# Gate sigmoids as tanh of half the input, and a later place for the SSM, the convolution and the pooling among a trunk's matmuls

### What does this kernel compute?

```python
for i in range(DEPTH):                       # 4 layers, D_MODEL 1024, MIX_W 256
    h = rmsnorm(x, norm1_g[i])
    proj = h @ w_in[i]                       # 1792 mixer columns, then 4 x 1024 gate columns
    ya = pool_mixer(...)                     # trailing means over 2/4/8/16 positions, group matmul, scale
    yb = ssm_mixer(...)                      # S5 scan, gelu, then z * sigmoid(z @ w_glu + b_glu)
    yc = shortconv_mixer(...)                # bg * conv3(cg * hx)
    yd = conformer_mixer(...)                # a * sigmoid(b), causal conv31, LayerNorm, silu
    gates = sigmoid(proj[..., OFF_GATE:] + b_gate[i])
    merged = sum_k gates[k] * (branches[k] @ w_branch[i, k])
    x = x + merged @ w_out[i]
    g, up = split(rmsnorm(x, norm2_g[i]) @ w_ffn_in[i])
    x = x + (silu(g) * up) @ w_ffn_out[i]
return rmsnorm(x, final_g), states
```

### Which lines change?

The gates' and the glu's Sigmoid becomes `Tanh` with scale 0.5; the bias rows are halved once, VectorE uses (tanh + 1) * y, and the missing factor 0.5 is put in at branch 1's sum (its glu has a second one) and at the residual add. The SSM starts 8 units later in each layer, the convolution follows it (units 64 to 83 in layers 1 to 3, 70 to 89 in layer 0, where it was 58 to 75), the pooling follows the convolution (83 or 89 on, where it was 77 on). The first ten gates use banks 0 to 3 only. P1 and P2 become rings of 8 groups, away from MG's memory, and CFM is loaded after `sch`'s weights instead of after `cfa`'s. The conformer's own `cfb` stays a Sigmoid.

```diff
-                out.append(("gate", k, j, bi, 2 * (pair % 3)))
+                out.append(("gate", k, j, bi, 2 * (pair % 2 if pair < 10 else (pair + 1) % 3)))
...
 def at_S(g, l):
-    return 20 + 2 * g if l else 34 + 5 * g // 4
+    return 28 + 2 * g if l else 42 + 3 * g // 2
...
-def at_conv(g):
-    return 58 + g
+def at_conv(g, l):
+    return at_Y(15, l) + 1 + g
-def at_pool(g):
-    return 77 + g
+def at_pool(g, l):
+    return at_conv(19, l) + g
...
-    P1 = PR
-    EXT = A.alloc([2, 10 * NCH], BF16, at=mg0); P2 = A.alloc([NG, NCH], BF16, at=mg0)
+    P1 = A.alloc([8, NPC], BF16, at=x0 + 2 * HW); P2 = A.alloc([8, NPC], BF16, at=x0 + 2 * HW + 1024)
+    h0b = A.alloc([NG, NS], BF16, at=x0 + 2 * HW + 2048)
+    EXT = A.alloc([2, 10 * NCH], BF16, at=mg0)
...
             def pooling(l):
-                yield 77
+                yield at_conv(18, l)
                 for q in range(4):
                     pe.wait_ge(*at("pr%d" % q, l))
-                pe.wait_ge(*at("act", ("cv", l, 15)))
...
                 for i in range(8):
-                    yield 79 + i
+                    yield at_conv(21, l) + 3 * i // 2
                     act.wait_ge(*at("dve", ("ln", l, i)))
...
-                        copy(sg[:, sgi % 3, 0:n], ps, AF.Sigmoid, bias=bias).then_inc(*up("act", free))
+                        copy(sg[:, sgi % 3, 0:n], ps, AF.Tanh, scale=0.5, bias=bias).then_inc(*up("act", free))
...
                         elif gate_i == 10:
+                            dve.wait_ge(*at("pe", ("ln", l, 15)))
+                            settle()
+                        elif gate_i == 25:
                             dve.wait_ge(*at("act", ("silu", l, 7)))
...
-                            dve.tensor_tensor(out=mg, in0=sg[:, sgi % 3, 0:n], in1=pb, op=ALU.mult).then_inc(*up("dve", ("free", l, t)))
+                            dve.scalar_tensor_tensor(out=mg, in0=sg[:, sgi % 3, 0:n], scalar=1.0, in1=pb, op0=ALU.add, op1=ALU.mult).then_inc(*up("dve", ("free", l, t)))
...
+                            if a == 1:
+                                ins = dve.scalar_tensor_tensor(out=mg, in0=tm[:, gate_i % 2, 0:n], scalar=0.5, in1=mg, op0=ALU.mult, op1=ALU.add)
...
+                    if st[0] == "n2":
+                        ins = dve.scalar_tensor_tensor(out=xv, in0=pv, scalar=0.5, in1=xv, op0=ALU.mult, op1=ALU.add)
...
-                if key[0] == "cfa":
+                if key[0] == "sch":
                     l = key[1]
...
                     load(CFM.rearrange("p g s n -> p (g s n)"), cfm_d[l], "cfm", l)
```

More of the change, by code:

```diff
@@ L122, in when @@
     return {"dt": -6, "e0": -6, "e1": -6, "mag": -6, "sin": -6, "e2": -6, "k0": -5, "k1": -5, "w2": 12, "V0": 0, "V1": 0,
-            "B": 1 + 9 * i // 4, "G": 1 + 9 * i // 4, "toe": 3 + 9 * i // 4, "SB": 3 + 9 * i // 4, "Y1": 3 + 9 * i // 4, "phi": 18,
-            "t": 19 + i, "n": 20 + i, "tab": 20 + i}[what]
+            "B": 2 + 3 * i, "G": 2 + 3 * i, "toe": 5 + 3 * i, "SB": 5 + 3 * i, "Y1": 5 + 3 * i, "phi": 26,
+            "t": 27 + i, "n": 28 + i, "tab": 28 + i}[what]
 class Arena:
@@ L319, in program @@
     ybr = (PN, UN, BG, VN)
-    P1 = PR
-    EXT = A.alloc([2, 10 * NCH], BF16, at=mg0); P2 = A.alloc([NG, NCH], BF16, at=mg0)
+    P1 = A.alloc([8, NPC], BF16, at=x0 + 2 * HW); P2 = A.alloc([8, NPC], BF16, at=x0 + 2 * HW + 1024)
+    h0b = A.alloc([NG, NS], BF16, at=x0 + 2 * HW + 2048)
+    EXT = A.alloc([2, 10 * NCH], BF16, at=mg0)
     cm0 = mg0 + 2 * 5 * NCH
     CFM = A.alloc([NG, 5, 128], BF16, at=cm0)
-    tl = A.alloc([2, 2, NCH], F32, at=cm0); mu = A.alloc([NCH], F32, at=cm0 + 1088); rs = A.alloc([NCH], F32, at=cm0 + 1360)
-    vt = A.alloc([NCH], F32, at=cm0 + 1632)
+    ln0 = cm0 + 3200
+    tl = A.alloc([2, 2, NCH], F32, at=ln0); mu = A.alloc([NCH], F32, at=ln0 + 1088); rs = A.alloc([NCH], F32, at=ln0 + 1360)
+    vt = A.alloc([NCH], F32, at=ln0 + 1632)
     st_o = cm0 + NG * 320
@@ L465, in ssm_out @@
                     pe.matmul(ps[:, 0:NCH], lhsT=Y1[:, g, :], rhs=UR[:, g, :], start=True, stop=False)
-                    pe.matmul(ps[:, 0:NCH], lhsT=W1[:, g, :], rhs=P1[:, g, :], start=False, stop=False)
-                    pe.matmul(ps[:, 0:NPC], lhsT=W2[:, g, :], rhs=P2[:, g, 0:NPC], start=False, stop=True).then_inc(*up("pe", ("Y", l, g)))
+                    pe.matmul(ps[:, 0:NPC], lhsT=W1[:, g, :], rhs=P1[:, g % 8, :], start=False, stop=False)
+                    pe.matmul(ps[:, NPC:NCH], lhsT=W1[:, g, :], rhs=h0b[:, g, :], start=False, stop=False)
+                    pe.matmul(ps[:, 0:NPC], lhsT=W2[:, g, :], rhs=P2[:, g % 8, :], start=False, stop=True).then_inc(*up("pe", ("Y", l, g)))
                 yield at_Y(15, l) + 1
@@ L470, in ssm_out @@
                 pe.wait_ge(*at("act", ("z", l, 14)))
-                pe.matmul(PS[:, 6, 0:NG], lhsT=identF, rhs=pend[:, 0, :], start=True, stop=False)
-                pe.matmul(PS[:, 6, 0:NG], lhsT=swapF, rhs=pend[:, 1, :], start=False, stop=True).then_inc(*up("pe", ("hend", l)))
+                pe.matmul(PS[:, 6, 480:480 + NG], lhsT=identF, rhs=pend[:, 0, :], start=True, stop=False)
+                pe.matmul(PS[:, 6, 480:480 + NG], lhsT=swapF, rhs=pend[:, 1, :], start=False, stop=True).then_inc(*up("pe", ("hend", l)))
             def conv(l):
                 for g in range(NG + 2):
-                    yield at_conv(g)
+                    yield at_conv(g, l)
                     if g < NG:
@@ L509, in pooling @@
                 for g in range(NG):
-                    yield at_pool(g)
+                    yield at_pool(g, l)
                     ps = PS[:, 6 + g % 2, :]
@@ L538, in mixers @@
                         pe.wait_ge(*at("act", ("po", l, 15)))
-                    if t == FIRST["gate", 2] + 2:
+                    if t == FIRST["gate", 2] + 10:
                         pe.wait_ge(*at("dve", ("spc", l)))
@@ L780, in ssm_out @@
                     act.wait_ge(*at("so_hp", l - 1))
-                copy(hep, PS[:, 6, 0:NG]).then_inc(*up("act", ("hend", l)))
+                copy(hep, PS[:, 6, 480:480 + NG]).then_inc(*up("act", ("hend", l)))
             def conv(l):
                 for g in range(NG):
-                    yield at_conv(g)
+                    yield at_conv(g, l)
                     act.wait_ge(*at("pe", ("cv", l, g)))
@@ L792, in conv @@
                     copy(sqc[:, g % 2, :], PS[:, 4 + g % 2, 0:NCH], AF.Square).then_inc(*up("act", ("cv", l, g)))
-                yield 76
+                yield at_conv(18, l)
                 act.wait_ge(*at("pe", ("ln", l, 15)))
                 copy(mu, PS[:, 6, 0:NCH], scale=1.0 / C).then_inc(*up("act", ("mu", l)))
-                yield 77
+                yield at_conv(19, l)
                 act.wait_ge(*at("dve", ("var", l)))
@@ L1070, in head @@
                 side(-5)
+                half = parT[:, 0:L4 * NPAR].rearrange("p (l n) -> p l n", l=L4)[:, :, 16:PSC_ROW]
+                ts(("half", 0), half, half, 0.5, None, ALU.mult)
                 for p, bi in enumerate(ORDER):
@@ L1090, in ssm @@
                 dve.memset(P2[:, :, 0:1], 0.0)
-                dve.tensor_copy(out=P1[:, :, NPC:NCH], in_=h0s[:, 0]).then_inc(*up("dve", ("P0", l)))
+                dve.tensor_copy(out=h0b, in_=h0s[:, 0]).then_inc(*up("dve", ("P0", l)))
                 def factors(g):
                     tb, Tg = tabr[:, g % 3], Tb[:, g % 2, :]
-                    dve.tensor_tensor(out=P1[:, g, 1:NPC], in0=tb[:, 0, 0:NPC - 1], in1=Tg[:, 0:NPC - 1], op=ALU.mult)
+                    if g >= 8:
+                        dve.wait_ge(*at("pe", ("Y", l, g - 8)))
+                    dve.tensor_tensor(out=P1[:, g % 8, 1:NPC], in0=tb[:, 0, 0:NPC - 1], in1=Tg[:, 0:NPC - 1], op=ALU.mult)
                     dve.tensor_copy(out=gend[:, g:g + 1], in_=Tg[:, NPC - 1:NPC])
                     dve.tensor_copy(out=endt[:, :, g:g + 1], in_=tb[:, :, NPC - 1:NPC])
-                    dve.tensor_tensor(out=P2[:, g, 1:NPC], in0=tb[:, 1, 0:NPC - 1], in1=Tg[:, 0:NPC - 1], op=ALU.mult).then_inc(*up("dve", ("P", l, g)))
+                    dve.tensor_tensor(out=P2[:, g % 8, 1:NPC], in0=tb[:, 1, 0:NPC - 1], in1=Tg[:, 0:NPC - 1], op=ALU.mult).then_inc(*up("dve", ("P", l, g)))
                 for g in range(NG):
@@ L1138, in conv @@
                 for i in range(8):
-                    yield 78 + i
+                    yield at_conv(20, l) + 3 * i // 2
                     if i >= 2:
@@ L1168, in mixers @@
                                 dve.wait_ge(*at("act", ("free", l, LAST["scc"])))
-                                dve.wait_ge(*at("pe", ("Y", l, 15)))
                                 settle()
@@ L1181, in mixers @@
                             dve.wait_ge(*at("pe", ("mm", l, t + 1)))
-                        dve.tensor_tensor(out=UN[:, a, c0:c0 + n], in0=sg[:, sgi % 3, 0:n], in1=UN[:, a, c0:c0 + n], op=ALU.mult).then_inc(
```

(24 more changed lines are left out.)

### Where does the old version spend its time?

The page is one execution under the profiler, slowest core; times in us unless marked ns, Lnnn a source line. Parts: engine busy times, 40 slices in busy tenths (PEclk is TensorE's granted clock), DMA queues, the critical chain, the costliest instruction groups (busy, mean ns, idle before and its releaser), DMA issues.

```text
span 4364.8 us, 66394 instructions; the slowest of 8 cores (4349.8 to 4364.8 us)
## 1 busy us (share of the span) xinstructions
PE 4093.2 (94%) x22504; PEld 2007.9 (46%) x22504; DVE 2059.0 (47%) x3944; ACT 1384.1 (32%) x2486; POOL 236.4 (5%) x417
## 2 busy tenths in 40 slices
PE   5689999999988999999989899999998899999998
PEld 2344444444444444444445444444444444444443
DVE  6535663532443665353255366544335446633234
ACT  4353332121325333212134533312123533320103
POOL 2000001000000000100000000010000000000000
PEclk8899999999999999999999999999999999999999
DMA  8523222231651322223264313122227232222222
GB/s 195 120 52 75 61 50 44 41 74 31 146 113 40 80 57 51 44 44 66 38 161 88 91 32 77 35 44 54 56 68 165 52 90 51 51 44 34 34 37 90
DMA packets 130791, 303.06 MB, mean 69 GB/s; under 512 B 15136, under 2 KB 74272, under 8 KB 125280
## 3 DMA queue, kind: packets, MB, share of 16 engines
q0 software_dynamic: 45648, 148.66, 21.0%
q1 hardware_dynamic: 82656, 123.43, 9.3%
q10 hardware_dynamic: 2160, 26.74, 1.6%
HBM read 364.20 MB, written 56.27 MB: 96 GB/s over the span
## 4 chain that ended last, share of the span: by engine, by line
PE 84%; DVE 4%; ACT 3%; issue 3%; SPq 3%; DMA 2%; DVEq 0%; ACTq 0%
PE ps L654 29%; PE ps L560 21%; PE ps L675 11%; PE ps L620 9%; PE ps L564 5%; PE ps L598 5%; SPq L1335 3%; ACT arena L705 2%; DMA arena<-tabs 2%; ACT L705 2%; DVE arena L1060 2%; PE ps L417 1%; PE ps L488 1%; DVE arena L929 1%; DMA arena<-prepc 1%
## 5 line engine op out<-in xcount | busy, mean ns | idle before, releaser
L654 PE MATMUL ps<-arena 128*128 128x512 bf16 (+1 forms) x7040 | 1300.4, 348 | 17.1 <-DVE arena L1250 12.0
L560 PE MATMUL ps<-arena 128*128 128x512 bf16 (+1 forms) x5120 | 1061.4, 352 | 9.4 <-DVE arena L1176 7.4
L705 ACT ACTIVATE arena<-ps 128x512 f32<-128x512 f32 (+6 forms) x968 | 442.7, 480 | 1740.0 <-PE ps L654 1186.6
L654 PEld LDWEIGHTS ps<-arena 128*128 128x128 bf16 x7040 | 629.3, 98 | 683.5 <-issue 25.3
L1250 DVE TENSOR_TENSOR arena<-arena,ps 128x512 bf16<-128x512 f32 (+1 forms) x440 | 266.6, 607 | 923.4 <-PE ps L654 887.0
L705 ACT ACTIVATE arena<-ps,arena 128x512 f32<-128x512 f32 (+2 forms) x765 | 470.3, 623 | 723.9 <-PE ps L560 565.7
L560 PEld LDWEIGHTS ps<-arena 128*128 128x128 bf16 x5120 | 464.2, 99 | 497.8 <-issue 33.2
L598 PE MATMUL ps<-arena 128*128 128x512 bf16 (+1 forms) x2240 | 466.8, 360 | 25.5 <-DVE arena L1165 20.6
L675 PE MATMUL ps<-arena 128*128 128x512 bf16 (+1 forms) x2560 | 474.8, 347 | 7.5 <-DVE arena L1250 7.5
L620 PE MATMUL ps<-arena 128*128 128x512 bf16 (+1 forms) x2240 | 458.7, 351 | 14.5 <-DVE arena L1212 9.6
L705 ACT ACTIVATE arena<-arena 128x512 bf16<-128x512 f32 (+10 forms) x649 | 352.0, 566 | 358.1 <-DVE arena L1228 244.5
(11 more groups left out here) (90 smaller groups left out, 1576.1 us busy)
## 6 DMA issues: line engine op xcount, KB each, us to landing
arena<-w_fi POOLq DMA_DIRECT2D x88, 512.0 KB, 5.4
arena<-w_gate POOLq DMA_DIRECT2D x64, 512.0 KB, 5.6
arena<-arena SPq DMA_DIRECT2D x384, 68.0 KB, 2.7
xscr<-arena ACTq DMA_DIRECT2D x12, 2048.0 KB, 7.7
arena<-xscr SPq DMA_DIRECT2D x12, 2048.0 KB, 11.4
arena<-xin SPq DMA_DIRECT2D x8, 2048.0 KB, 20.9
tabs<-arena SPq DMA_DIRECT2D x32, 512.0 KB, 3.2
arena<-tabs SPq DMA_DIRECT2D x64, 256.0 KB, 4.2
```

The lines of the kernel that those rows point to most:

```text
L560: ins = pe.matmul(ps, lhsT=wv[:, kt, cs], rhs=hB[:, kt, c0:c0 + n], start=(kt == 0), stop=(kt == DT - 1))
L654: ins = pe.matmul(PS[:, b0 + half, 0:n], lhsT=wv[:, half * DT + kt, :], rhs=hB[:, kt, c0:c0 + n], start=(kt == 0), stop=(kt == DT - 1))
L705: return act.activation(out=out, in_=in_, func=func, **kw)
```

### How long did it take before?

| | before |
|---|---|
| median of 3 runs | 4369.7 us (4358.47 to 4525.88) |
| the profiled execution | 4366.47 us |
| span of its slowest core | 4364.8 us (cores: 4349.8 to 4364.8) |
| mean granted clock, cores | 0.976 to 0.979 |
| TensorE busy | 4093.2 us (94%) |
| VectorE busy | 2059.0 us (47%) |
| ScalarE busy | 1384.1 us (32%) |
| chain that ended last | PE 84%, DVE 4%, ACT 3%, issue 3%, SPq 3%, DMA 2% |

### What happened to the run time?

New time over old: 0.9739, so faster.

The changed kernel took 4252.0, 4255.1 and 4257.4 us. Against the kernel before on the same chip its ratio is 0.9739, with a 95% interval of 0.9701 to 0.9776: faster, by some 110 us or 2.6%.

A forecast was written before the change was run, and what follows sets the result against it. TensorE, busy for 94% of the span, was taken to bound the kernel. The gain was 94 (Silu and pooling) + 35 (SSM start) - 45 - 5 (elsewhere) = 79, rounded to 80 us, giving 4290 us, range 4235 to 4350.

The forecast's parts named there:

- the main mechanism: Pooling stretch: if Tanh shares a table with Silu, most of ScalarE's 104 loads go; loss there about 94 us over four layers.
- I take back about 45 us of the 94 us: Gates and pooling: two pairs of banks for the first ten gates, denser ScalarE work and perhaps late matrices cost 45 us.
- the matrices "out of the way of those transfers": SSM start: the conformer's 2.6 MB of matrices no longer in the way of the rows' transfers, part of some 35 us.
- some 35 us at the SSM's start: L452: beginning eight units later, with matrices out of the way, removes the rows' wait and part of the scan's.
- The wait for the rows' transfers: SSM start, L452: TensorE's 22.1 us wait for the rows' transfers should be removed, within the some 35 us.
- The added operand forms on VectorE: VectorE: its added operand forms were claimed to be off the path.

### Why was the prediction wrong?

The forecast was 4290 us, 1.8% less than before, with a change within 2% as the likeliest outcome; the kernel took 4255 us and is 2.6% faster. The direction and the main mechanism were right, and the time lies inside the range of 4235 to 4350 us. The sum was too small, because most of a loss that was expected did not come and one gain was left out, and one of its reasons had the wrong sign.

**The main cause: ScalarE's table swaps.** Silu and Sigmoid want different tables, Silu and Tanh don't. Before, each pair of Silus among the gates cost two loads of 1.283 us, and TensorE waited 57.2 us for ScalarE at the pooling matmuls. With tanh, the loads fell from 104 to 44 and that wait to 2.5 us; the first 40 gates of layers 1 to 3 went from 97.9 to 81.6 us each. Tanh alone, in the old order, took 4313.2 us in one execution, 50 us less than the kernel before; four of its cores ran at a clock of 0.71 to 0.81 for some 120 us of layer 0, and the other four were 69 to 76 us faster than in the kernel before. The kernel before with the conformer's Silu turned into a Sigmoid, which removes the same 60 loads without tanh, took 4299.0 us in one execution, 69 us less. Taking tanh out of the changed kernel costs 72 us (4327.7 against 4255.1 us). So the swaps are worth some 70 us of the 108 us between the medians of the two kernels (4362.8 and 4255.1 us).

**Failed step: "I take back about 45 us of the 94 us".** The 94 us were the loss in the stretch with Silus and pooling (23.5 us in each layer, from the busy time and the clock of its windows). Half was to be given back because the first ten gates have only two pairs of banks and ScalarE gets more work side by side. Little of it shows: the gates' wait for banks (TensorE for VectorE's gate product) is 7.4 us over the four layers, where the kernel before has none, and the first 40 gates take 81.6 us with all the pooling in them, 77.2 us being what forty gates take with none. Measured against the full rate of its matmul columns, TensorE lost 86 us in the first 40 gates of the four layers before and 20 us after: 66 us came back where the forecast had 94 - 45 = 49 us. Of the 20 us that are left, 13 us are lost with tanh alone in the old order as well, so what the banks and the density cost is some 7 us and not 45 us. ScalarE's period for a gate, a pair of Silus and a pooling eviction was 0.69 + 1.12 + 0.38 + 2 * 1.28 = 4.7 us; without the loads it is 2.2 us, no more than the time that TensorE takes for the ten gate matmuls and the pooling group of one such period (ten gate matmuls of 512 columns alone are 2.2 us at the rate of its full windows). That could have been worked out from the trace of the kernel before. The two pairs of banks cost more with the swaps still there: the changed kernel with Sigmoid waits 20.1 us for them.

**Wrong sign: the matrices "out of the way of those transfers".** The late load of the conformer's 2560 KB was counted as help at the SSM's start. Loading them early again, with the mixers' constants that go ahead of them and nothing else changed, took 4230.3 us, 25 us less, and the loss among the state matmuls fell from 43 to 21 us. Early they land before the SSM's rows and tables are wanted; late they start 12 us ahead of the first state matmul (core 7, layer 1), fill the DMA engines (a share of 1.01) and stretch a table's transfer from a median of 4.2 us to 16.5 us. The forecast saw the high DMA share in the stretch and did not ask when each large transfer was issued.

**Right in size, for one of its two reasons: some 35 us at the SSM's start.** Measured in the same way, TensorE's loss from the first projection to the last state matmul fell from 132 to 101 us. The wait for the rows' transfers, 22.1 us, went as forecast; the wait for the scan stayed (34.6 and 32.0 us), since the late matrices put back what the later start had taken away. The later start by itself is worth 17 us beside late matrices and some 40 us beside early ones. That the changed kernel with Sigmoid in the gates took 35 us less than the kernel before (4327.7 against 4362.8 us) is no second proof of this term: there the SSM's start gave 36 us, the convolution's new place 20 us, and the gates lost 12 us.

**Not in the sum: the convolution's new place.** The forecast put no gain on it. Between the convolution's first matmul and the first gate TensorE lost 28 us over the four layers before and 8 us after, with tanh or without. With 66 and 31 us that makes 117 us, against 113 us by which the medians of the cores' spans fell.

**The added operand forms on VectorE are free, as forecast.** The gate product with its added scalar takes 606 ns on average, the plain product took 606 ns, and VectorE's busy time rose by 3.5 us in the whole kernel.

What stays open: what share of the 20 us at the convolution comes from its new neighbours and what from the removed waits; why the clock stayed low on four cores with tanh alone; whether the constants or the matrices are what disturbs the SSM. The convolution's new place was only run together with the rings and banks that it needs, since with the old memory its matrices and MG would overlap.

### What carries over to other kernels?

Look for ScalarE's functions that alternate in time and ask which of them can be written in a table that the other already has; a load of 1.28 us between activations of 0.4 to 0.7 us more than halves the engine's rate, even if its share over the span is a third. When such a limit goes, work out the new period of each engine from the rows before giving part of the gain back on suspicion. When a kernel's profile is read for what a change is worth, compare the cores with each other first: a clock that fell on some of them in one layer hid 20 of 70 us here. Before moving a large load, look up in the trace what small transfers are wanted in the 27 us that it takes: a load is best placed where nothing waits for the DMA engines, not where its own consumer is near.

### What did the hardware show that was not expected?

A swap costs its load and hardly more. In the kernel before, one period of ScalarE (start us, us, operation) was:

```profile
1334.36 1.28 ACT L705 ACT_TABLE_LOAD   x1
1335.66 0.69 ACT L705 ACTIVATE arena<-ps,arena 128x512 f32<-128x512 f32 x1
1336.37 1.28 ACT L705 ACT_TABLE_LOAD   x1
1337.66 1.12 ACT L705 ACTIVATE arena<-arena 128x272 bf16<-128x272 f32 x2
1338.69 0.38 ACT L705 ACTIVATE arena<-ps 128x272 bf16<-128x272 f32 x1
1339.08 1.28 ACT L705 ACT_TABLE_LOAD   x1
```

The load begins 0.02 us after the activation ahead of it ends, and the next activation starts 0.01 to 0.02 us after the load. The Trainium skill, in "ScalarE: Activation LUTs", section "What ACT_TABLE_LOAD costs", has 1283 ns for the load, which the trace matches to the nanosecond, and about 2.66 us for a switch with its drain; here a switch took 1.30 us, and the measurement decides. The same page of the Trainium skill, in "Table sets: the hidden batching unit", advises to batch activations by set; here a function was replaced so that neighbours in time share a set, and 60 of 104 loads went.

Tanh with a scale of 0.5 takes as long as Sigmoid: the group of 128x512 f32 evictions with a bias that holds both is at 686 ns a piece after and 687 ns before.
